# Down products of a feed-forward with the weights held and the tokens moving, in a fused two-block fp32 kernel

## The chip, the cores and the metric

One core of one Trainium2 chip runs the whole program. The metric is the device time of one execution in microseconds (us). The kernel before takes 2676.83 us, the median of three runs (2676.19 to 2676.96).

## The reference

The program computes two transformer-like blocks in fp32 on 256 tokens of width 1024. The first block has two layers; each has a feed-forward, a mixer, a second feed-forward and a gated projection ("ple"). The second block has two layers of attention with a mixture of experts. The change lies in the four feed-forwards of the first block:

```python
def half_ffn(x, g, w1, w3, w2):
    return x + 0.5 * swiglu(rmsnorm(x, g), w1, w3, w2)

def swiglu(h, w1, w3, w2):            # h: 256 x 1024, w1 and w3: 1024 x 2816, w2: 2816 x 1024
    return (jax.nn.silu(h @ w1) * (h @ w3)) @ w2
```

## The kernel before, in words

The program keeps `x` in SBUF with features on the partitions: `XC[:, k, t]` is feature tile k (8 tiles of 128) and token t. Weights stream from HBM through `ring`, 12 slots of 8 KB per partition. SyncE (SP) issues all these loads in one fixed order, and before each it waits for `w_used` of the slot that it will overwrite. TensorE gives a slot free by adding an increment to a later product: slots wait in the list `held`, and `mm` (L678) or `turn` (L687) takes one from its end for each product that carries no other signal. Everything is ordered by hand: each engine has one program of its own, with semaphores between them.

A feed-forward `f` (0 to 3) computes both matrix products by the seven-product scheme (Strassen and Winograd): operands are cut into 2 x 2 quadrants, and seven quadrant products replace eight. The sums and differences of quadrants are made by VectorE.

- The up products run over six groups g. Tokens (128 of them) are the stationary operand, up to 512 weight columns the moving one. The gated hidden values are turned (`turn_quadrant`) so that the hidden features lie on the partitions, in `HT`.
- The down products (`down(n, js)`, L1005 to L1044) contract over 11 tiles of 128 hidden features per quadrant, taken as j = 0 to 5 (two tiles each, the last one tile). For each of the products n = 1 to 7 and each tile, one `mm` has `left` = 128 hidden features x 128 tokens as stationary operand, and `right` = 128 hidden features x 512 output features of w2 (or a difference of w2 quarters in `TA` = SX or `TB`) as moving operand. The result has tokens on the partitions. It gathers in a PSUM bank of its own over all j.
- In the trace one fp32 `mm` appears as two MATMUL records (and two LDWEIGHTS records); a turn appears as one of each. So 77 products in `down` are 154 records.
- The end of a feed-forward: the last products are 1, 2, 6, 7, 4, 5, 3, each for j = 4 and 5. VectorE (L2475 to L2513) adds the banks into four quadrants c11, c21, c22, c12 of the area `SG`, with a signal `c_out` for each. These have tokens on partitions, so `turn_output` (L1059) has TensorE turn each quadrant by four turns into a bank: 11 behind product 7, 21 behind product 5, 22 and 12 behind product 3. `add_x` (L2486) then adds half of the bank to `x` with one `scalar_tensor_tensor`.
- After feed-forward 0 and 2 TensorE does a piece of modulation (a product with 128*32 tiles, weights from the ring), then the column sum of the norm (`late_sum`, which needs the squares of the new `x`: VectorE, ScalarE, VectorE), another piece of modulation, and the mixer. After feed-forward 1 it does one piece of modulation and then the gate products of ple. After feed-forward 3 it goes straight to the gate products, which wait for `x` scaled by the gain (`for_ple`, written to `H`).
- The mixers compute their wide products by the same seven-product scheme (`seven`, L774). Where `by_tokens` is false they have 128 x 128 of weights as stationary operand and 128 tokens as moving one.

Of the kernel before, what the change touches and what calls it, by code (L numbers as in the profile page):

```python
# [9 lines left out]
ALU = mybir.AluOpType  # L10
# [3 lines left out]
P = 128  # L14
# [166 lines left out]
def two_blocks(nc, T, out):  # L181

    with ExitStack() as ctx:
# [15 lines left out]
        bank = [ctx.enter_context(nc.psum_tensor(f"bank{i}", [P, 512], F32)) for i in range(8)]  # L199
# [5 lines left out]
        def area(at, *dims):  # L205

            n = int(np.prod(dims))
            assert at + n <= 19328
            v = AR[:, at:at + n]
            if len(dims) == 2:  # L210
                v = v.rearrange("p (a b) -> p a b", b=dims[1])
            if len(dims) == 3:
                v = v.rearrange("p (a b c) -> p a b c", b=dims[1], c=dims[2])
            return v
# [4 lines left out]
        def halves(b, n=S):  # L219

            return bank[b][:, :].rearrange("p (a b) -> p a b", b=n)
# [10 lines left out]
        full = [sem(f"full{i}") for i in range(8)]  # L232
# [3 lines left out]
        x_ready = sem("x_ready")  # L236
# [8 lines left out]
        def sig(name):  # L245

            if name not in named:
                named[name] = sem(name)
            return named[name]
# [29 lines left out]
        def filled(eng, name, i=None):  # L279

            b, n, step, _ = tiles[name]
            eng.wait_ge(full[b], n + 1 if i is None else n + 1 + step * i)
            return b
# [15 lines left out]
        QUAD = {"11": 0, "22": 1, "12": 2, "21": 3}  # L299
# [3 lines left out]
        SG = area(9216, 4, 512)  # L303
        TA, TB = SX[:, :], area(14336, SLOT)
        RC = area(19072, 2)

        def hidden_sums(j):

# [363 lines left out]
        def _(pe):  # L672
# [4 lines left out]
            def mm(o, lhsT, rhs, start, stop, signal=None):  # L677
                ins = pe.matmul(o, lhsT, rhs, start=start, stop=stop, skip_group_check=True)  # L678
                if signal is not None:
                    ins.then_inc(signal, 1)  # L680
                elif held:

                    ins.then_inc(w_used[held.pop()], 1)

            def turn(o, src, signal=None):
                n = src.shape[0]
                ins = pe.transpose(o, src, ident[0:n, 0:n])  # L687
                if signal is not None:
                    ins.then_inc(signal, 1)
                elif held:  # L690
                    ins.then_inc(w_used[held.pop()], 1)
# [6 lines left out]
            def fill(name, b, i=None, step=0, counted=True):  # L698


                tiles[name] = (b, fills[b], step, takes[b])
                if i is not None:
                    pe.wait_ge(free[b], takes[b] + step * i)
                elif takes[b]:
                    pe.wait_ge(free[b], takes[b])
                fills[b] += 1
                takes[b] += counted
                return b
# [166 lines left out]
            def feed_forward(f):  # L875
                if f == 3:
                    modulation_columns(7)
                first, pre = H_AT[f"ffn{f}"] - 8, f"f{f}."
                X, Y, Z, TT = half_banks(f)
# [90 lines left out]
                for g in range(6):  # L970
# [19 lines left out]
                    if g == 0:  # L990
                        column_sum()
                        if f == 0:
                            pe.wait_ge(sig("p_in"), 32)
                            for l in range(2):
                                b = fill(f"p{l}", TT[1 - l])
# [8 lines left out]
                place = {1: X[0], 2: Y[0], 6: Z[0], 7: Y[1], 5: X[1], 3: Z[1], 4: TT[1]}  # L1004

                def down(n, js):

                    b = place[n]
                    if js[0] == 0:
                        fill(f"{pre}d{n}", b, counted=n == 1)  # L1010
                    for j in js:
                        if n == 1:
                            loaded[f, "down", j] = [(s, 16 * c + 16) for s, c, _ in (loads.next() for _ in range(2))]
                        lo, hi = loaded[f, "down", j]
                        if n in (1, 2) and j % 2 == 0:
                            emptied(pe, f"{pre}t{'11' if n == 1 else '12'}{j + 1}")
                        if n in (1, 2, 3):
                            arrive(lo if n == 1 else hi)
                        if n in (3, 5, 6, 7):
                            pe.wait_ge(sig("sums"), 28 * f + 4 * j + 4 + {5: 1, 6: 2, 7: 3, 3: 4}[n])  # L1020
                        if n in (4, 5, 6, 7):
                            pe.wait_ge(sig({5: "t1", 6: "t2", 7: "t3", 4: "t4"}[n]), 12 * f + j + 7)
                        count = 1 if j == 5 else 2
                        a, h = down_half(f, j, 0), down_half(f, j, 1)
                        for k in range(count):
                            at = slice((2 * j + k) * P, (2 * j + k + 1) * P)
                            left = {1: HT[:, 0, at], 2: HT[:, 2, at], 4: HT[:, 1, at], 7: HT[:, 3, at]}.get(n)
                            if left is None:
                                left = hidden_sums(j)[:, {5: 0, 6: 1, 3: 2}[n], k * P:(k + 1) * P]
                            right = {1: a[:, k, 0], 2: h[:, k, 0], 3: h[:, k, 1], 4: h[:, k, 0], 7: a[:, k, 1]}.get(n)  # L1030
                            if right is None:
                                right = (TA if n == 5 else TB)[:, D * (j % 2) + 512 * k:D * (j % 2) + 512 * (k + 1)]
                            end = k == count - 1
                            signal = full[b] if j == 5 and end else None
                            if end and n == 2 and j < 5:
                                signal = sig("down")
                            if end and n == 4 and j < 4:
                                signal = sig("down")
                            mm(bank[b][:, :], left, right, j == 0 and k == 0, j == 5 and end, signal)
                        if n == 4 and j < 4:  # L1040
                            held.extend(s for s, _ in loaded[f, "down", j])

# [13 lines left out]
                    for n in (1, 2, 6, 7, 5, 3, 4):  # L1056
                        down(n, (j,))

                def turn_output(q, b):  # L1059

                    pe.wait_ge(sig("c_out"), 4 * f + ("11", "21", "22", "12").index(q) + 1)
                    fill(f"{pre}x{q}", b, counted=False)
                    for k in range(4):
                        turn(bank[b][:, k * P:(k + 1) * P], SG[:, QUAD[q], k * P:(k + 1) * P], full[b] if k == 3 else None)

                down(1, (4, 5))
                down(2, (4, 5))
                down(6, (4, 5))
                down(7, (4, 5))
                turn_output("11", TT[0])  # L1070
                down(4, (4, 5))
                down(5, (4, 5))
                turn_output("21", place[1])
                down(3, (4, 5))
                for j in (4, 5):
                    held.extend(s for s, _ in loaded[f, "down", j])
                turn_output("22", 1)
                turn_output("12", 2)


            def stay_awake(b, v, count, name=None):

# [15 lines left out]
            for g in range(2):  # L1098
                for t in range(2):
                    b = fill(f"x{t}{g}", 4 + 2 * g + t, counted=False)  # L1100
# [976 lines left out]
        def _(dve):  # L2077
# [14 lines left out]
            def stt(o, a, s, b, op0, op1):  # L2092
                return dve.scalar_tensor_tensor(out=o, in0=a, scalar=s, in1=b, op0=op0, op1=op1)
# [172 lines left out]
            def feed_forward(f, after):  # L2266
                pre = f"f{f}."
# [47 lines left out]
                def hidden(q, g):  # L2315

                    n, t = PAIRS[g // 2][1], int(q[0]) - 1
                    if q == "12":
                        emptied(dve, f"{pre}xd{g - 1}")
                        b = filled(dve, f"{pre}xd{g}")  # L2320
                        stt(SG[:, 2, 0:n], bank[b][:, 0:n], RC[:, 0:1], SG[:, 2, 0:n], ALU.mult, ALU.mult).then_inc(free[b], 1)
                        return
                    name, part, at = {"11": ("y", 0, 1), "22": ("z7", 2, 2), "21": ("z4", 1, 3)}[q]
                    emptied(dve, f"{pre}{name}{g}")
                    dve.wait_ge(sig("silu"), 3 * (3 * f + g // 2) + at)
                    stt(SG[:, QUAD[q], 0:n], PART[:, part, 0:n], RC[:, t:t + 1], SG[:, QUAD[q], 0:n],
                        ALU.mult, ALU.mult).then_inc(sig("hid"), 1)
# [157 lines left out]

                def add_x(q):  # L2486

                    b = filled(dve, f"{pre}x{q}")
                    t, k = int(q[0]) - 1, 4 * int(q[1]) - 4
                    xs = XC[:, k:k + 4, t * P:(t + 1) * P]  # L2490
                    stt(xs, halves(b, P), 0.5, xs, ALU.mult, ALU.add).then_inc(x_ready, 1)

                def for_ple(n):

# [811 lines left out]
        def _(act):  # L3306
# [82 lines left out]
            def feed_forward(k, after):  # L3389
# [23 lines left out]
                def silu(q, g):  # L3413

                    n, t = PAIRS[g // 2][1], int(q[0]) - 1
                    if q == "12":
                        b = filled(act, f"{pre}xd{g}")
                        f(SG[:, 2, 0:n], bank[b][:, 0:n], ACT.Silu, scale=RC[:, 0:1]).then_inc(free[b], 1)
                        return
                    name, part = {"11": ("y", 0), "22": ("z7", 2), "21": ("z4", 1)}[q]  # L3420
                    emptied(act, f"{pre}{name}{g}")
                    f(SG[:, QUAD[q], 0:n], PART[:, part, 0:n], ACT.Silu, scale=RC[:, t:t + 1]).then_inc(sig("silu"), 1)

# [6 lines left out]
                def column_root():  # L3430
# [3 lines left out]
                    emptied(act, f"norm.ffn{k}")  # L3434
                    f(RC, RC, ACT.Exp, scale=-0.5).then_inc(std_ready, 1)
                    act.wait_ge(std_ready, NORM_NO[f"ffn{k}"] + 1)
# [820 lines left out]
```

## Time and profile before

| | us |
|---|---|
| median of three runs | 2676.83 |
| the profiled execution | 2673.82 |
| its span, from the first to the last instruction | 2672.0 |
| TensorE matmul, busy | 2455.9 (92%) |
| TensorE weight load, busy | 1391.7 (52%) |
| VectorE busy | 1066.1 (40%) |
| ScalarE busy | 463.3 (17%) |
| mean granted TensorE clock | 0.963 of full speed |

The four feed-forwards end at about 222, 556, 802 and 1179 us of the span. TensorE's clock digit is 9 (90% or more) in each of the page's slices of that stretch. A start in the timeline is counted from the span's start; the length of a merged group reaches from its first start to its last end, and since matmuls are pipelined, neighbouring groups overlap. The pace of a stream is read from start to start.

### The profile page before, as it was taken

The page shows a single profiled execution, that of the slowest core. Times are in us where ns is not written, and L with a number is a line of the kernel's source. Part 1 is how long each engine was busy: PE and PEld are TensorE (multiplying, and loading weights), DVE is VectorE, ACT ScalarE, POOL GpSimd, SP SyncE. Part 2 cuts the span into 40 slices and gives each one's busy share as a digit, 9 for nine tenths or more (in the row PEclk, how much of TensorE's full clock was granted, in tenths as well). Part 3 has the DMA queues.
Part 4 walks back from the last instruction along what each step waited for, and adds up shares of the span by engine and source line. Part 5 has one row for each costly group of instructions (what it writes and reads, how often), then busy time and mean ns, then how long its engine had stood idle before and what let it go on. Part 6 is the DMA issues. An engine that isn't in the chain of part 4 may idle for free.

```text
span 2672.0 us, 27990 instructions
## 1 busy us (share of the span) xinstructions
PE 2455.9 (92%) x11251; PEld 1391.7 (52%) x11251; DVE 1066.1 (40%) x1763; ACT 463.3 (17%) x909; POOL 55.2 (2%) x73
## 2 busy tenths in 40 slices
PE   9999999999999999999999999989889998565657
PEld 5446754464548864559876643333335764221213
DVE  6455554555566654556335632111113252010102
ACT  1101411011113312112223420000002231000001
POOL 0000000000000000012001000000000000000000
PEclk9999999999999999999999999999999999777878
DMA  8457754563459554567422269999998339999998
GB/s 287 143 219 264 275 218 144 218 235 127 172 206 307 197 205 157 205 186 175 150 81 91 91 256 413 428 428 429 428 427 279 110 111 350 429 428 428 428 428 341
DMA packets 215709, 701.07 MB, mean 262 GB/s; under 512 B 14425, under 2 KB 124217, under 8 KB 189945
## 3 DMA queue, kind: packets, MB, share of 16 engines
q1 hardware_dynamic: 208160, 686.72, 67.5%
q10 hardware_dynamic: 5088, 8.33, 1.0%
q0 software_dynamic: 2352, 4.51, 0.8%
q8 instruction: 77, 1.26, 0.2%
q14 instruction: 32, 0.25, 0.0%
HBM read 695.35 MB, written 4.06 MB: 262 GB/s over the span
## 4 chain that ended last, share of the span: by engine, by line
PE 78%; DMA 17%; DVE 3%; issue 1%; ACT 0%; SPq 0%; ACTq 0%; DVEq 0%; POOL 0%
PE bank L678 76%; DMA ring<-moe_w 16%; PE bank L687 2%; DVE AR L2087 1%; DMA ring<-ada_w 1%; DMA ring<-m_w_in 0%; ACT AR L3310 0%; SPq L4048 0%; DVE AR L2090 0%; DMA AR<-vec 0%; DVE AR L2785 0%; DVE AR L3067 0%; DVE H L2090 0%; DVE AR L3182 0%; DVE AR L3066 0%
## 5 line engine op out<-in xcount | busy, mean ns | idle before, releaser
L678 PE MATMUL bank<-ring,AR 128*32 128x512 f32 (+4 forms) x3720 | 920.7, 669 | 168.6 <-DMA ring<-moe_w 161.3
L678 PEld LDWEIGHTS bank<-ring,AR 128*32 128x32 f32 (+2 forms) x3720 | 339.7, 152 | 702.6 <-issue 633.8
L3310 ACT ACTIVATE AR<-bank 128x512 f32<-128x512 f32 (+4 forms) x347 | 184.2, 539 | 1622.2 <-PE bank L678 1078.5
L678 PE MATMUL bank<-AR 128*128 128x512 f32 (+15 forms) x1476 | 397.2, 445 | 18.9 <-DVE AR L3162 7.2
L678 PE MATMUL bank<-H,ring 128*128 128x256 f32 (+3 forms) x2096 | 407.5, 358 | 1.8 <-DVE H L2090 0.8
L678 PE MATMUL bank<-ring,H 128*32 128x512 f32 (+3 forms) x1376 | 373.2, 514 | 2.8 <-DMA ring<-ada_w 1.8
L678 PEld LDWEIGHTS bank<-H,ring 128*128 128x128 f32 (+1 forms) x2096 | 342.3, 188 | 60.6 <-issue 21.7
L2087 DVE TENSOR_TENSOR AR<-AR,bank 128x512 f32<-128x512 f32 (+2 forms) x204 | 124.4, 620 | 578.8 <-PE bank L678 578.0
L678 PEld LDWEIGHTS bank<-AR 128*128 128x128 f32 (+7 forms) x1476 | 206.1, 185 | 160.2 <-issue 128.4
L678 PEld LDWEIGHTS bank<-ring,H 128*128 128x128 f32 (+1 forms) x1376 | 197.6, 168 | 151.4 <-issue 117.7
L2087 DVE TENSOR_TENSOR SX<-ring 128x1024 f32<-128x1024 f32 (+3 forms) x64 | 97.6, 1525 | 290.1 <-PE bank L678 263.4
L678 PE MATMUL bank<-SX,AR 128*128 128x512 f32 (+5 forms) x424 | 150.7, 513 | 2.5 <-ACT SX L3310 2.2
L3310 ACT ACTIVATE AR<-AR 128x512 f32<-128x512 f32 (+7 forms) x174 | 101.4, 613 | 228.7 <-DVE AR L2087 157.2
L2087 DVE TENSOR_TENSOR H<-H,bank 128x512 f32<-128x512 f32 x56 | 38.6, 689 | 209.0 <-PE bank L678 209.0
L687 PEld LDWEIGHTS bank<-cst,AR 128*128 128x128 f32 (+2 forms) x629 | 72.3, 141 | 83.4 <-issue 53.2
L687 PE MATMUL bank<-cst,AR 128*128 128x128 f32 (+2 forms) x629 | 99.3, 280 | 10.4 <-DVE AR L2087 7.2
L678 PEld LDWEIGHTS bank<-SX,AR 128*128 128x128 f32 (+2 forms) x424 | 70.5, 179 | 62.2 <-issue 48.6
L2087 DVE TENSOR_TENSOR ring<-ring 128x1024 f32<-128x1024 f32 (+3 forms) x64 | 97.3, 1520 | 13.1 <-DMA ring<-m_w_in 12.6
L2087 DVE TENSOR_TENSOR AR<-AR 128x256 f32<-128x256 f32 (+8 forms) x186 | 93.5, 531 | 20.2 <-ACT AR L3310 18.0
L2087 DVE TENSOR_TENSOR ring<-ring,AR 128x1024 f32<-128x1024 f32 (+3 forms) x48 | 77.4, 1619 | 5.0 <-PE bank L678 5.0
L2087 DVE TENSOR_TENSOR AR<-ring,SX 128x1024 f32<-128x1024 f32 (+3 forms) x48 | 77.7, 1619 | 0.1
L3310 ACT ACTIVATE AR<-bank,AR 128x512 f32<-128x512 f32 (+3 forms) x96 | 51.6, 557 | 99.2 <-PE bank L678 52.3
(154 smaller groups left out, 1135.0 us busy)
## 6 DMA issues: line engine op xcount, KB each, us to landing
ring<-moe_w SPq DMA_DIRECT2D x164, 2048.0 KB, 18.0
ring<-ffn_w SPq DMA_DIRECT2D x104, 1024.0 KB, 9.6
ring<-ada_w SPq DMA_DIRECT2D x48, 1024.0 KB, 7.4
ring<-moe_w SPq DMA_DIRECT2D x36, 1024.0 KB, 6.1
ring<-m_w_in SPq DMA_DIRECT2D x26, 1024.0 KB, 11.9
ring<-ffn_w SPq DMA_DIRECT2D x32, 768.0 KB, 7.6
ring<-even_w_in SPq DMA_DIRECT2D x24, 1024.0 KB, 7.6
AR<-moe_w SPq DMA_DIRECT2D x18, 512.0 KB, 7.2
```

What stands on the lines that cost most here:

```text
L678: ins = pe.matmul(o, lhsT, rhs, start=start, stop=stop, skip_group_check=True)
L687: ins = pe.transpose(o, src, ident[0:n, 0:n])
L2087: return dve.tensor_tensor(o, a, b, op)
L3310: return act.activation(o, i, func, **kw)
```

## The change

Each product of `down` becomes four: the 128 x 512 piece of weights is cut into four stationary operands of 128 x 128, and the 128 tokens move. The result of m = 0 to 3 goes to columns 128m to 128m + 127 of the same bank, with output features on the partitions. So the quadrants in `SG` have the layout of `XC` already: `turn_output` is gone, and `add_x` reads `SG` in SBUF where it read a bank. At the end TensorE waits for the fourth `c_out` itself, where the last turns waited for it.

```diff
+        def features_by_tile(v):
+
+            return v.rearrange("p (j n) -> p j n", n=P)
...
-                            mm(bank[b][:, :], left, right, j == 0 and k == 0, j == 5 and end, signal)
+                            for m in range(4):
+                                mm(bank[b][:, m * P:(m + 1) * P], right[:, m * P:(m + 1) * P], left,
+                                   j == 0 and k == 0 and m == 0, j == 5 and end, signal if m == 3 else None)
...
-                def turn_output(q, b):
-
-                    pe.wait_ge(sig("c_out"), 4 * f + ("11", "21", "22", "12").index(q) + 1)
-                    fill(f"{pre}x{q}", b, counted=False)
-                    for k in range(4):
-                        turn(bank[b][:, k * P:(k + 1) * P], SG[:, QUAD[q], k * P:(k + 1) * P], full[b] if k == 3 else None)
-
                 down(1, (4, 5))
                 down(2, (4, 5))
                 down(6, (4, 5))
                 down(7, (4, 5))
-                turn_output("11", TT[0])
                 down(4, (4, 5))
                 down(5, (4, 5))
-                turn_output("21", place[1])
                 down(3, (4, 5))
                 for j in (4, 5):
                     held.extend(s for s, _ in loaded[f, "down", j])
-                turn_output("22", 1)
-                turn_output("12", 2)
-
+                pe.wait_ge(sig("c_out"), 4 * f + 4)
...
-                    b = filled(dve, f"{pre}x{q}")
+                    dve.wait_ge(sig("c_out"), 4 * f + ("11", "21", "22", "12").index(q) + 1)
                     t, k = int(q[0]) - 1, 4 * int(q[1]) - 4
                     xs = XC[:, k:k + 4, t * P:(t + 1) * P]
-                    stt(xs, halves(b, P), 0.5, xs, ALU.mult, ALU.add).then_inc(x_ready, 1)
+                    stt(xs, features_by_tile(SG[:, QUAD[q], :]), 0.5, xs, ALU.mult, ALU.add).then_inc(x_ready, 1)
```

## Rows read from the trace of the kernel before

**Rows 1.** Page, part 4: the chain that ended last, by engine.

```profile
PE 78%; DMA 17%; DVE 3%; issue 1%; ACT 0%; SPq 0%; ACTq 0%; DVEq 0%; POOL 0%
```

**Rows 2.** Windows: us; busy of PE, PEld, DVE, ACT, POOL; PEclk, DMA share, GB/s.

```profile
163.00:199.00 36.00, 36.00 (x86) 15.91 (x85) 18.90 (x26) 1.77 (x2) 0.00 (x0) 1.00 0.65 236
260.00:297.00 37.00, 37.00 (x334) 37.00 (x333) 24.40 (x42) 8.99 (x19) 0.00 (x0) 1.00 0.61 230
```

**Rows 3.** Timeline (start us, us, engine, line, operation): PE, down products of feed-forward 0.

```profile
162.89 7.03 PE L678 MATMUL bank<-ring,AR 128*128 128x512 f32 x16
...
174.91 7.03 PE L678 MATMUL bank<-ring,AR 128*128 128x512 f32 x16
```

**Rows 4.** Timeline, PE: mixer products with 128 tokens moving.

```profile
259.78 3.73 PE L678 MATMUL bank<-H,ring 128*128 128x128 f32 x32
263.35 1.95 PE L678 MATMUL bank<-AR,SX 128*128 128x128 f32 x16
...
295.51 1.95 PE L678 MATMUL bank<-AR,ring 128*128 128x128 f32 x16
```

**Rows 5.** Lines by form: weight loads of the tokens-moving products, busy and mean.

```profile
L678 PEld LDWEIGHTS bank<-AR,ring 128*128 128x128 f32 x416 | 50.9, 192 | 0.8
```

**Rows 6.** Timeline, PE: end of feed-forward 0.

```profile
212.68 0.60 PE L687 MATMUL bank<-cst,AR 128*128 128x128 f32 x4
213.11 2.74 PE L678 MATMUL bank<-ring,AR 128*128 128x512 f32 x6
...
221.28 0.60 PE L687 MATMUL bank<-cst,AR 128*128 128x128 f32 x4
222.22 0.66 PE L687 MATMUL bank<-cst,AR 128*128 128x128 f32 x4 [0.34 <-DVE AR L2087]
222.81 3.64 PE L678 MATMUL bank<-ring,H 128*32 128x512 f32 x32
226.38 1.13 PE L678 MATMUL bank<-AR,cst 128*128 128x256 f32 x4
227.44 3.64 PE L678 MATMUL bank<-ring,H 128*32 128x512 f32 x32
```

**Rows 7.** Timeline, DVE: end of feed-forward 0.

```profile
221.48 0.69 DVE L2087 TENSOR_TENSOR AR<-AR,bank 128x512 f32<-128x512 f32 x1 [1.00 <-PE bank L678]
222.09 0.68 DVE L2093 SCALAR_TENSOR_TENSOR XC<-bank,XC 128x512 f32<-128x512 f32 x1
222.92 0.69 DVE L2093 SCALAR_TENSOR_TENSOR XC<-bank,XC 128x512 f32<-128x512 f32 x1
223.53 0.68 DVE L2087 TENSOR_TENSOR AR<-AR 128x512 f32<-128x512 f32 x1
```

**Rows 8.** Timeline: mixer 0's weight loads (second row within the first) and who waits.

```profile
222.58 25.82 SPq L4038 DMA_DIRECT2D ring<-m_w_in  x11
228.60 3.46 SPq L4038 DMA_DIRECT2D ring<-m_w_in  x2
239.53 1.22 DVE L2087 TENSOR_TENSOR ring<-ring 128x1024 f32<-128x1024 f32 x1 [7.17 <-DMA ring<-m_w_in]
246.76 3.69 PE L678 MATMUL bank<-ring,H 128*128 128x256 f32 x16 [0.33 <-DVE AR L2099]
```

**Rows 9.** Windows: the same loads' bandwidth (columns as in rows 2).

```profile
226.00:240.00 14.00, 14.00 (x95) 9.08 (x88) 4.57 (x11) 1.49 (x3) 0.00 (x0) 1.00 1.09 354
```

**Rows 10.** Timeline: end of feed-forward 1.

```profile
560.34 7.17 PE L678 MATMUL bank<-H,ring 128*128 128x256 f32 x32
557.89 1.14 DVE L2090 TENSOR_SCALAR H<-XC,col 128x256 f32<-128x256 f32 x4
```

**Rows 11.** Timeline, DVE: the first weights of mixer 1.

```profile
817.88 1.23 DVE L2087 TENSOR_TENSOR ring<-ring 128x1024 f32<-128x1024 f32 x1 [5.41 <-DMA ring<-m_w_in]
828.22 1.23 DVE L2087 TENSOR_TENSOR ring<-ring,SX 128x1024 f32<-128x1024 f32 x1 [0.71 <-PE bank L678]
```

**Rows 12.** Timeline: end of feed-forward 3.

```profile
1183.15 4.15 PE L678 MATMUL bank<-H,ring 128*128 128x256 f32 x18 [0.84 <-DVE H L2090]
```

## The prediction, made before the changed kernel was run

> **What bounds the kernel now.** First the page's chain, by engine: 78% of the span is TensorE's own work, 17% DMA [rows 1]. Then windows on the stretch that is changed: in 163 to 199 us, inside the down products of feed-forward 0, TensorE is busy 36.00 of 36.00 us at granted clock 1.00 (the 2.4 GHz level), and VectorE only 18.90 us [rows 2]. So in the down products every nanosecond per record counts, and VectorE's work there is covered. Then the timelines of the four ends, where the engines hand over to each other. The expert stages further on wait for DMA, but their loads are released by TensorE's progress, so I let a delay of the first block pass through to the end in full.
>
> **Change 1: one product becomes four.** Before, one round of j takes 28 records of 128x512 (7 products, 2 tiles, 2 records), and two rounds start at 162.89 and 174.91 us [rows 3]: 12.02 / 28 = 429.3 ns a record. A feed-forward has 77 products = 154 records, 66.11 us.
>
> The new form is already in this trace: mixer products with 128x128 weights held and 128 tokens moving, with H or AR moving and ring or SX held. From 259.78 to 295.51 us there are 320 records: 20 products of 16 (three parts of seven products, the last one's end left out; rows of x32 are two products): 35.73 / 320 = 111.66 ns a record, equal in rows of all three operand pairs (1.79 us per 16) [rows 4]. VectorE was busier there than it is in the down products (24.40 of 37 us) and the clock was 1.00 [rows 2], so I expect neither contention nor a clock loss that this pace doesn't contain. Waits stand between these products too, without a visible gap. A feed-forward now has 616 such records: 68.78 us. Cost: 68.78 - 66.11 = +2.67 us for each of four, +10.7 us. Four narrow records cost 446.6 ns where a wide one cost 429.3: about 4 ns each beyond a quarter of the wide one.
>
> The weight load hides so far: a load lasts 192 ns [rows 5], but its successor starts each 111.66 ns, overlapped. The Trainium skill ("TensorE: Matmul & The Clock Gate", section "Back-to-back issue gap") speaks against this change: in a stream of load and matmul pairs it gives some 81 ns at 128 columns and 131 ns at 512, so four narrow ones would cost 2.5 times a wide one. By that the down products would grow by some 97 us in each feed-forward, as an estimate from that page. The trace shows 1.04 times, and the measured rows decide.
>
> **Change 2: the turns go.** I take T = the end of product 3's records on TensorE (221.28 in feed-forward 0). Turn 11 takes 212.68 to 213.11, 0.43 us, all on the path [rows 6]; turn 21 lies likewise between products 5 and 3. So T moves by 2.67 - 0.87 = +1.80 us in each feed-forward. Product 3 comes sooner behind product 5 by some 0.3 us; VectorE's idle time before its last sum, 1.00 us [rows 7], covers that in feed-forwards 0 and 2, and in 1 and 3 (where it scales x in between) it is about used up, which I count as 0.
>
> Behind T, before: turn 22 at 221.28, a wait for the last sum c12, turn 12 at 222.22, next product at 222.81 = T + 1.53 [rows 6]. After: TensorE waits for the same sum, so it goes on at T + 0.94, 0.59 us sooner. What is behind this new wait on TensorE's queue is the modulation or the gate products. What each end makes of it:
>
> - Feed-forward 1: behind its modulation the gates start at 560.34, with the last H begun at 557.89 and written in 1.14 us [rows 10]. The gates don't wait, and 0.59 us sooner (559.75 on this scale) they still don't. Gain 0.59 in full: net 1.80 - 0.59 = +1.21.
> - Feed-forward 2: its end repeats the pattern of rows 6, where the norm's sum at 226.38 comes 5.10 us after T; modulation alone, which there takes from 222.81 to the sum at most 3.57 us, would be done by T + 4.5 if it began at T + 0.94. The sum therefore hangs on VectorE, whose chain starts from c12 as before. It gains only the gap between the two last adds to x, 222.92 - 222.09 - 0.60 = 0.23 us, which was the wait for turn 12 (0.60 is the step between such adds without a wait, as 222.92 to 223.53) [rows 7]. Net 1.80 - 0.23 = +1.57. The mixer's weights come a little later (below), but VectorE had them at 817.88 and next waited for TensorE at 828.22 [rows 11], so there are some microseconds of slack.
> - Feed-forward 3: the gates stop at 1183.15 for H [rows 12]. That is written behind the adds to x, and c12, which begins this chain, isn't sooner; a scaling of x lies between c12 and the adds there, in which turn 12 was done, so no gap goes as in 2. Net +1.80 (+1.57 if one does).
> - Feed-forward 0: here DMA sets the end. SP's first load for mixer 0 goes out at 222.58, for it needs the slot that is released last, and that is on the first record of turn 12. From then the loads are saturated at 354 GB/s until VectorE gets its weights at 239.53, and TensorE waits for what VectorE makes of them at 246.76 [rows 6, 8, 9]. After the change the four releases fall to the first four modulation products. In the second piece of modulation, from 227.44, the third such product released a load at 228.60, 1.16 us behind the start [rows 6, 8], and four products run abreast (128*32 each), so the fourth is done with it. So the load goes out at about T + 0.94 + 1.17 = T + 2.11 where it was T + 1.30: 0.81 us later. The queue is full from there on, so mixer 0 is late by that. Net 1.80 + 0.81 = +2.61.
>
> Sum: 2.61 + 1.21 + 1.57 + 1.80 = **+7.2 us**.
>
> **Change 3: add_x reads SBUF.** No row shows a scalar_tensor_tensor of this size from SBUF. The nearest: tensor_tensor of 128x512 takes 0.69 us with a bank operand and 0.68 without, and scalar_tensor_tensor with a bank 0.68 [rows 7]. I take 0. Bounds: 16 adds, of which the last two of each end can be on the path; at 0.05 us either way (the spread over such rows is 0.01) -0.4 to +0.4 us. The Trainium skill ("VectorE: DVE Perf Modes", the section on the TRN2 errata) has a table in which a PSUM source costs 62 cycles more than an SBUF one. By it each add would save some 0.065 us, about 0.3 us in all at the three ends where adds lie on the path; rows 7 show no such difference.
>
> The extra non-signalling products inside `down` also release the up slots sooner; DMA isn't what TensorE waits for in there (0.65 DMA share in rows 2), so nothing is gained.
>
> The profiled execution took 2673.82 us, span 2672.0. I expect 2673.8 + 7.2 = 2681.0 for a like one. The median of the runs lies 3.0 us above that execution (0.11%), so the median becomes 2676.8 + 7.2 = **2684.0 us** (+0.27%). About 0.2%, 5.4 us, is what a measurement of this kernel can tell from no change.
>
> **Rivals.**
>
> A. Not slower: the narrow pace is that of the array alone. The turns show it: four in 0.43 us, 107.5 ns each [rows 6], a quarter of a wide record (107.3). The 4 ns more of rows 4 would be something of the mixers (their operands or the two addresses that alternate), and absent in `down`. Then +10.7 falls to 0 and the sum is 7.2 - 10.7 = -3.5 us: 2673.3 us. It decides at 109 ns: with 7.2 us from 616 x 4 = 2464 records, the time is unchanged at 111.66 - 2.9 = 108.7 ns. For it: the turns stand in the same stage. Against: their weight load is a transpose's and shorter, and rows 4 have exactly the shapes and places of the new form.
>
> B. The loads stop hiding: many more pairs in a row, and each record costs its load, 192 ns [rows 5]. (192 - 111.66) x 2464 = +198 us: about 2882 us. Against: 320 pairs in a row in rows 4 without a gap. This is the direction of the skill's rule above.
>
> C. Mixer 0 isn't held up further by its loads, because the release isn't what I think: its net is then 1.80, the sum +6.4 us, 2683.2 us. This only shades the forecast. In the other direction, if mixer 1's or ple's loads have less slack than I read, up to 0.8 us at each of two more ends and the lost 0.59 and 0.24: about +9.6 us, 2686.4 us.
>
> **How the numbers follow.** Forecast with its shades (C included) 0.84: own range 2682.3 to 2686.5. A, with a pace anywhere from 107.3 to 110, 0.12: 2673 to 2680. B 0.02. Something else, 0.02, to either side. The range 2679.0 to 2687.0 takes in the forecast's case and part of A. Slower by over 0.2% (above 2682.2): 0.80 of the forecast's 0.84, and B: 0.82. Within 0.2%: what is left of the forecast and nearly all of A, 0.15. Faster by over 0.2%: 0.03.
>
> **What would show it.** In the profile after: rows of x32 and more with 128x128 at 111.7 ns a record in the down products; a round of j in 112 x 111.66 = 12.51 us where it was 12.02; the modulation after feed-forward 0 some 0.94 us behind product 3's end; first m_w_in load 1.17 us behind the modulation's start; TensorE's start at 246.76 moved by 2.6 us; the ends of feed-forwards further apart by 2.6, 3.8, 5.4 and 7.2 us. The prediction is wrong if the narrow pace isn't 111.7 (A, B), if the clock drops in the down products, or if the expert stages start later but end no later.

## The result and the profile after

The changed kernel takes 2683.81 us, the median of nine runs (2682.62 to 2688.49), against 2676.83 before (nine runs, 2675.65 to 2678.37, but for one of 5110.45): ratio 1.0033, 95% interval [1.0024, 1.0042]. A later run of the same kernel gave 2684.04 against 2677.0, 1.0027 [1.0016, 1.0037]. So it is slower by some 7 us, and 2684.0 was forecast.

The profiled execution is one of the slower ones: 2688.2 us, span 2686.4, which is 14.4 us more than the profiled execution before. About half of that is lost elsewhere than at the four feed-forwards and what is behind them, and one has to take it out before the steps can be read. The page after:

```profile
PE 2462.6 (92%) x13035; PEld 1543.9 (57%) x13035; DVE 1066.2 (40%) x1763; ACT 463.5 (17%) x909; POOL 53.5 (2%) x73
...
L682 PE MATMUL bank<-AR,ring 128*128 128x128 f32 (+3 forms) x2256 | 270.2, 280 | 0.0
```

1784 MATMUL records more: 4 x (616 - 154 - 16) = 1784. VectorE's busy time is unchanged. The weight load's share went from 52% to 57%.

The down products in the timeline of TensorE, and a window on them (columns as in rows 2):

```profile
164.83 7.31 PE L682 MATMUL bank<-AR,ring 128*128 128x128 f32 x64
171.98 1.95 PE L682 MATMUL bank<-AR 128*128 128x128 f32 x16
173.76 1.95 PE L682 MATMUL bank<-AR,ring 128*128 128x128 f32 x16
175.55 1.95 PE L682 MATMUL bank<-AR,SX 128*128 128x128 f32 x16
177.34 7.31 PE L682 MATMUL bank<-AR,ring 128*128 128x128 f32 x64
```

```profile
165.00:201.00 36.00, 36.00 (x324) 36.00 (x324) 18.62 (x25) 1.77 (x2) 0.00 (x0) 1.00 0.60 221
```

A round of j, 112 records, takes 177.34 - 164.83 = 12.51 us where it took 12.02 [rows 3]: 111.7 ns a record, the pace of [rows 4]. The clock stayed at 1.00, the 2.4 GHz level.

The end of feed-forward 0, TensorE and then VectorE, to be held against [rows 6, 7]:

```profile
222.00 2.84 PE L682 MATMUL bank<-AR,ring 128*128 128x128 f32 x24
225.63 3.64 PE L682 MATMUL bank<-ring,H 128*32 128x512 f32 x32 [0.78 <-DVE AR L2082]
229.47 1.13 PE L682 MATMUL bank<-AR,cst 128*128 128x256 f32 x4 [0.20 <-DVE AR L2082]
```

```profile
224.88 0.69 DVE L2082 TENSOR_TENSOR AR<-AR,bank 128x512 f32<-128x512 f32 x1 [0.67 <-PE bank L682]
225.49 1.29 DVE L2088 SCALAR_TENSOR_TENSOR XC<-AR,XC 128x512 f32<-128x512 f32 x2
226.69 0.69 DVE L2082 TENSOR_TENSOR AR<-AR 128x512 f32<-128x512 f32 x1
```

T, the end of product 3, is 222.00 + 24 x 0.1117 = 224.68. TensorE goes on at T + 0.95 and reaches the norm's sum at T + 4.79 (5.10 before), behind a wait for VectorE of 0.20. The two last adds to x run without a gap from SBUF, two in 1.29 us.

The next table gives how much later the same VectorE instruction starts than in the profile before, at places between the stages. `again` is a second profile of the changed kernel (span 2681.1).

| later than before, us | after | again |
|---|---|---|
| start-up, until 59 us | 1.59 | 1.67 |
| last sum of feed-forward 0 | 3.40 | 3.48 |
| in mixer 0, 301 us | 2.73 | 3.28 |
| start of feed-forward 1, 393 us | 4.90 | 2.48 |
| start of feed-forward 2, 600 us | 6.12 | 3.70 |
| in mixer 1, 910 us | 8.65 | 6.46 |
| last sum of feed-forward 3 | 10.46 | 8.28 |
| second block, 1300 us | 13.95 | 9.34 |
| near the end, 2661 us | 14.4 | 9.1 |

The steps at the four feed-forwards with what is behind each: 2.73 - 1.59 = 1.14, 6.12 - 4.90 = 1.22, 8.65 - 6.12 = 2.53 and 10.46 - 8.65 = 1.81, together 6.7 us (in `again` 1.61, 1.22, 2.76, 1.82, together 7.4). The other steps are of three kinds. One is a wait of TensorE for the ada weights (of a modulation at the end of mixer 0), which ends with a load: it was 1.85 us before and is 2.33 in after and 1.05 in `again`, where 0.80 of the 1.61 us is so given back (3.28 to 2.48 in the table). The second is the clock: windows of after, and then of `again` at the same kind of place (columns as in rows 2):

```profile
20.00:27.00 7.00, 4.68 (x8) 2.19 (x9) 6.96 (x7) 0.00 (x0) 0.00 (x0) 0.76 1.07 314
321.00:327.00 6.00, 4.80 (x32) 1.57 (x32) 5.44 (x8) 4.47 (x5) 0.00 (x0) 0.72 1.10 349
1256.00:1262.00 6.00, 5.75 (x30) 4.47 (x31) 2.03 (x6) 2.42 (x5) 0.14 (x1) 0.72 0.70 221
```

```profile
321.00:327.00 6.00, 5.53 (x41) 2.88 (x42) 5.07 (x8) 4.93 (x6) 0.00 (x0) 1.00 1.10 350
1253.00:1259.00 6.00, 5.67 (x38) 4.68 (x39) 3.81 (x9) 2.36 (x5) 0.23 (x1) 1.00 0.72 220
```

In three places the granted clock fell for a while to the 1.2 GHz level: at start-up, behind a wait of 2.33 us for the ada weights, and behind one of 2.46 us for GpSimd. Some 1.6 us is lost at start-up and 1.7 us at each of the other two. The one at start-up is in six of the ten profiles of this study, of kernels with narrow and with wide products; in the profile before it happens to be missing.

The third kind is GpSimd. Its small transfers behind feed-forward 3, first before, then after, with TensorE's row at the end:

```profile
1180.81 4.35 POOL L3986 DMA_DIRECT2D AR<-na_rpb  x2 [0.29 <-POOL AR L3983]
1195.61 4.30 POOL L3986 DMA_DIRECT2D AR<-na_rpb  x2 [10.45 <-issue]
1209.24 4.31 POOL L3986 DMA_DIRECT2D AR<-na_rpb  x2 [9.34 <-issue]
1222.02 4.30 POOL L3986 DMA_DIRECT2D AR<-na_rpb  x2 [8.47 <-issue]
...
1235.08 2.87 POOL L3992 COPY AR<-AR 32x56 f32<-32x56 f32 x3 [6.73 <-DMA AR<-hot]
```

```profile
1191.27 4.36 POOL L3981 DMA_DIRECT2D AR<-na_rpb  x2 [0.29 <-POOL AR L3978]
1206.28 4.30 POOL L3981 DMA_DIRECT2D AR<-na_rpb  x2 [10.65 <-issue]
1221.29 4.31 POOL L3981 DMA_DIRECT2D AR<-na_rpb  x2 [10.72 <-issue]
1237.84 4.31 POOL L3981 DMA_DIRECT2D AR<-na_rpb  x2 [12.24 <-issue]
...
1255.08 1.06 POOL L3987 COPY AR<-AR 32x56 f32<-32x56 f32 x3 [10.90 <-DMA AR<-hot]
...
1256.25 1.09 PE L682 MATMUL bank<-AR 32*56 32x256 f32 x16 [2.46 <-POOL AR L3987]
```

From the first transfer to the copies it was 54.3 us and is 63.8 us, and TensorE now waits at the end of it. From 1300 us to the end little changes: the step over the whole second block behind that is +0.5 and -0.2 us, and between -1.5 and +1.3 us in the nine profiles taken after the one of before. So the delay of the first block did pass through, as the prediction took it to.

### The profile page after: what moved, and what is told of

Same layout as the page of the kernel before. It is cut to its first block, busy times and chain, and to the rows that moved or that the text cites. A ratio compares the mean times of both kernels' runs of the same rounds, so it can differ in the third digit from the quotient of the medians.

```text
span 2686.4 us, 31539 instructions
## 1 busy us (share of the span) xinstructions
PE 2462.6 (92%) x13035; PEld 1543.9 (57%) x13035; DVE 1066.2 (40%) x1763; ACT 463.5 (17%) x909; POOL 53.5 (2%) x73
## 4 chain that ended last, share of the span: by engine, by line
PE 75%; DMA 17%; DVE 3%; issue 2%; POOL 1%; ACT 1%; SPq 0%; ACTq 0%; DVEq 0%
PE bank L682 73%; DMA ring<-moe_w 16%; PE bank L691 2%; DVE AR L2082 1%; POOL AR L3981 1%; DMA ring<-ada_w 1%; DMA ring<-m_w_in 0%; ACT AR L3305 0%; DMA AR<-hot 0%; SPq L4043 0%; DVE AR L2085 0%; DMA AR<-vec 0%; SPq L4033 0%; DVE AR L2780 0%; DVE XC L2088 0%
## 5 line engine op out<-in xcount | busy, mean ns | idle before, releaser
L682 PE MATMUL bank<-ring,AR 128*32 128x512 f32 (+4 forms) x3280 | 725.5, 678 | 169.4 <-DMA ring<-moe_w 162.1
L682 PEld LDWEIGHTS bank<-ring,AR 128*32 128x32 f32 (+2 forms) x3280 | 256.0, 147 | 605.4 <-issue 536.6
L682 PE MATMUL bank<-AR 128*128 128x128 f32 (+14 forms) x1740 | 399.0, 402 | 21.2 <-DVE AR L3157 7.2
L682 PEld LDWEIGHTS bank<-AR 128*128 128x128 f32 (+6 forms) x1740 | 230.9, 186 | 143.0 <-issue 111.0
L682 PE MATMUL bank<-AR,ring 128*128 128x128 f32 (+3 forms) x2256 | 270.2, 280 | 0.0
L682 PEld LDWEIGHTS bank<-AR,ring 128*128 128x128 f32 (+2 forms) x2256 | 259.6, 190 | 6.6 <-issue 1.0
L682 PE MATMUL bank<-SX,AR 128*128 128x512 f32 (+5 forms) x336 | 109.7, 492 | 2.5 <-ACT SX L3305 2.2
L691 PE MATMUL bank<-cst,AR 128*128 128x128 f32 (+2 forms) x565 | 89.0, 280 | 10.1 <-DVE AR L2082 5.9
L682 PE MATMUL bank<-AR,SX 128*128 128x128 f32 x736 | 89.4, 275 | 1.1 <-ACT AR L3305 1.1
L682 PEld LDWEIGHTS bank<-AR,SX 128*128 128x128 f32 x736 | 85.7, 192 | 1.3 <-issue 1.3
```

## The experiments

Each expectation was on record before its run. Medians are given beside that of the kernel before in the same session (2677.0 us, 24 runs, for `again`, `narrow_only`, `no_turns` and `early`; 2675.8 us, 17 runs, for the other four).

**again**, the changed kernel unaltered.

> The changed kernel, unaltered, for a second profile. Its nine runs fall into two groups, five at 2682.6 to 2683.8 us and four at 2686.7 to 2688.5; the profiled one (2688.2) is of the upper group. Theory 1: the upper group is an execution in which TensorE's granted clock fell to its lower level for 3.41 us behind a wait (at 322 us, behind 2.33 us for ada weights, and at 1257 us, behind 2.46 us for GpSimd), 1.7 us lost each time; a profile of a run near 2683 has at least one of the two less, and its ends of feed-forwards still shift by about 1.1, 1.2, 2.5 and 1.8 us. Rival: the upper group is slower everywhere, and a run near 2683 has smaller shifts at the feed-forwards themselves.

Median 2684.04 us (eight runs, 2681.69 to 2688.57). The profile (span 2681.1) has neither of the two later dips, and its steps at the feed-forwards are those of the table, so theory 1 stands for them. But "two groups" doesn't: with eight more runs the values fill the gap between them. Runs of the kernel before, too, lay between 2674.2 and 2680.2. Dips and waits that come or not in each execution would give such a spread; two profiles of this kernel can't show more.

**narrow_only**, change 1 alone:

```diff
-                            mm(bank[b][:, :], left, right, j == 0 and k == 0, j == 5 and end, signal)
+                            for m in range(4):
+                                mm(bank[b][:, m * P:(m + 1) * P], right[:, m * P:(m + 1) * P], left,
+                                   j == 0 and k == 0 and m == 0, j == 5 and end, signal if m == 3 else None)
```

> The kernel before with the narrow products alone: 128x128 of weights held, 128 tokens moving, and the turns kept, which here turn a quadrant that is in the layout of x already (so x gets it turned). Theory 1: 616 records at 111.66 ns per feed-forward in place of 154 at 429.3: +2.67 us each, +10.7 us, about 2687.5 us, plus up to 3 us where a wait or a clock dip follows. Rival: the narrow pace costs less in down than in the mixers and part of what was measured for the whole change lies in the new end; then well below 2684.

Median 2687.94 us (five runs), +10.9 us, ratio 1.0042 [1.0027, 1.0056]. The last sum of each feed-forward comes 2.68, 2.69, 2.68 and 2.68 us later from the start of that feed-forward; 2.67 was worked out.

**wide_cut**, the kernel before with the tokens still held, but cut into four:

```diff
+                            for m in range(4):
+                                mm(bank[b][:, m * P:(m + 1) * P], left, right[:, m * P:(m + 1) * P],
+                                   j == 0 and k == 0 and m == 0, j == 5 and end, signal if m == 3 else None)
```

> The kernel before with each wide product cut into four along the moving operand: the same 128 tokens held four times, 128 of the outputs moving each time, everything else as before. Theory 1: a record with 128 moving columns takes 111.66 ns whichever operand is held, so each feed-forward ends 2.67 us later, as in the run with the narrow products alone: about 2687.5 us. Rival: the 4 ns beyond a quarter of a wide record come from holding w2, that is from loading new weights each time; then the pace here is nearer to 107.3 ns and the time nearer to 2677.

Timeline of TensorE in this kernel, one round of j and the start of the next:

```profile
164.75 7.31 PE L678 MATMUL bank<-ring,AR 128*128 128x128 f32 x64
171.90 1.95 PE L678 MATMUL bank<-AR 128*128 128x128 f32 x16
173.69 1.95 PE L678 MATMUL bank<-ring,AR 128*128 128x128 f32 x16
175.47 1.95 PE L678 MATMUL bank<-SX,AR 128*128 128x128 f32 x16
177.26 2.96 PE L678 MATMUL bank<-ring,AR 128*128 128x128 f32 x25
```

112 records in 12.51 us, 111.7 ns each, and 2.68 us a feed-forward. The profiled run took 2684.83 us; the median of three runs, 2690.67 us (2684.83 to 2692.3), ratio 1.0052 [1.0036, 1.0068], lies above the 2687.5 expected, and three runs are too few to read closer. So the cost of change 1 is that of records with 128 columns, whichever operand is held; that w2 is now the held one costs nothing by itself. What the 4 ns are stays open: the four turns of [rows 6] have 128 columns too and took 107.5 ns each.

**no_turns**, changes 2 and 3 alone, with wide products:

```diff
-                            for m in range(4):
-                                mm(bank[b][:, m * P:(m + 1) * P], right[:, m * P:(m + 1) * P], left,
-                                   j == 0 and k == 0 and m == 0, j == 5 and end, signal if m == 3 else None)
+                            mm(bank[b][:, :], left, right, j == 0 and k == 0, j == 5 and end, signal)
```

> The changed kernel with wide products again (128 tokens held, 512 outputs moving) and no turns: VectorE adds the quadrants to x as they lie, so the turning is left out. Theory 1 (parts add up): the shifts measured at the four ends of the changed kernel less 2.67 us each: 1.13, 1.15, 2.52, 1.81 become -1.5, -1.5, -0.2, -0.9, together -4.1 us, about 2672.7 us. If the release of the last slots were what sets mixer 0 (as the prediction had it), its end gives -0.1 where theory 1 gives -1.5, and the sum is about -2.7 us, 2674.1 us.

Median 2674.0 us (ten runs), -3.0 us, ratio 0.9987 [0.9978, 0.9997]. The last sums come 0.88 us sooner in every feed-forward (0.87 worked out). With what is behind them the steps are +0.35, -1.46, +0.14 and -0.87 us. The second, third and fourth are as expected to within 0.4 us. The first, +0.35, is neither's number but far nearer to the rival's -0.1 than to theory 1's -1.5: mixer 0's weights reached VectorE 19.28 us behind the last sum (18.05 before, below), and TensorE waited 1.87 us for what VectorE makes of them (0.33 before). -0.88 + 1.23 = +0.35: here the weights set the end, and they came later, as the prediction had it. The median, too, is the rival's (2674.1) and not theory 1's (2672.7), though the interval, -5.9 to -0.8 us, holds both. The two parts measured alone add up to 10.9 - 3.0 = 7.9 us, for 7.0 of the whole, which such intervals can't tell apart.

**early**, the changed kernel with the last four slots released sooner:

```diff
                 down(7, (4, 5))
+                held.extend(loaded[f, "down", j][0][0] for j in (5, 4))
                 down(4, (4, 5))
                 down(5, (4, 5))
-                down(3, (4, 5))
-                for j in (4, 5):
-                    held.extend(s for s, _ in loaded[f, "down", j])
+                down(3, (4,))
+                held.append(loaded[f, "down", 4][1][0])
+                down(3, (5,))
+                held.append(loaded[f, "down", 5][1][0])
```

> The changed kernel with the last four ring slots released sooner: the two first-half slots behind product 7, the second-half slot of j = 4 inside product 3, so the first loads of the next stage go out 2 to 9 us sooner. Theory 1 (new): mixer 0 gains nothing, since there the load that VectorE waits for is released by the second piece of modulation; mixer 1 gains the 1.1 us for which TensorE waited behind its weights; and the loads behind feed-forward 3 meet GpSimd's small transfers less, so TensorE's 2.5 us wait for GpSimd and the clock dip behind it (1.7 us) go where they were: median 2680 to 2682.5 us, upper group gone. Rival (the prediction's view of mixer 0): also 0.8 us or more gained there. Second rival: earlier loads collide with GpSimd's transfers more, and the upper group stays.

Median 2681.85 us (ten runs), ratio to before 1.0016 [1.0007, 1.0026]: 2.2 us less than `again`, though the two intervals overlap. Mixer 1's step is 1.46 us where it was 2.53 and 2.76, mixer 0's 0.92 where it was 1.14 and 1.61, and TensorE waits 0.7 us for ScalarE where it waited for GpSimd. So each of the three places gains. Mixer 0's part is more than theory 1 gave it (nothing) and less than the rival did: 0.22 us from after, 0.69 from `again`. But theory 1's reason is refuted: the weights came 3.4 to 3.9 us sooner behind the last sum (below), though the load that VectorE waits for, the fifth, went out at the same 6.80 us behind it. It stands in a full queue, and the four before it went out sooner. TensorE then didn't wait for them at all, so its own work is what is left of the step. The runs still spread to 2684.84 us; "upper group gone" did not come true.

Mixer 1 shows what the release does. First ScalarE's copy of a bank and TensorE's row behind it in the kernel before; then VectorE's first row that waits for weights and the same two rows, in after and in `early` (without the copy):

```profile
827.75 0.36 ACT L3310 ACTIVATE AR<-bank 128x256 f32<-128x256 f32 x1
828.26 2.02 PE L678 MATMUL bank<-AR,SX 128*128 128x128 f32 x16
```

```profile
826.53 1.23 DVE L2082 TENSOR_TENSOR ring<-ring 128x1024 f32<-128x1024 f32 x1 [6.44 <-DMA ring<-m_w_in]
...
834.40 0.31 ACT L3305 ACTIVATE AR<-AR 128x8 f32<-128x8 f32 x2 [18.79 <-DVE AR L2082]
836.19 0.31 ACT L3305 ACTIVATE AR<-AR 128x8 f32<-128x8 f32 x2 [1.48 <-DVE AR L2085]
836.40 0.36 ACT L3305 ACTIVATE AR<-bank 128x256 f32<-128x256 f32 x1
...
836.91 2.02 PE L682 MATMUL bank<-AR,SX 128*128 128x128 f32 x16 [1.11 <-ACT AR L3305]
```

```profile
818.75 1.22 DVE L2084 TENSOR_TENSOR ring<-ring 128x1024 f32<-128x1024 f32 x1 [0.84 <-DMA ring<-m_w_in]
...
833.67 2.02 PE L682 MATMUL bank<-AR,SX 128*128 128x128 f32 x16
```

ScalarE's copy of a bank stands in its program behind four tiny operations of 8 columns, these wait for VectorE, and VectorE waits for the weights. TensorE needs the copy: it starts 0.51 us behind the copy's start both before (828.26 - 827.75) and after (836.91 - 836.40).

**rpb_short**, the changed kernel with less for GpSimd to fetch:

```diff
-                for h in range(8):
+                for h in range(2):
                     pool.dma_start(RPBT[0:31, 7 * h:7 * h + 7], ...
...
-                pool.wait_ge(hot_in, 16 * 12)
+                pool.wait_ge(hot_in, 16 * 6)
```

> The changed kernel, in which GpSimd fetches the position bias of two heads in place of eight (six are left out), behind feed-forward 3. Theory 1: in the changed kernel GpSimd's small transfers run beside the next stage's weight loads, end at 1252 to 1255 us and hold TensorE up by 1.7 to 2.5 us, where before it was 0.7 us for ScalarE; with fewer of them that wait is 0.7 us again, and a clock dip behind it goes too: median 2681.5 to 2683 us. Rival: the wait behind GpSimd is scatter of these two profiles, and the median stays at 2684.

In the profile GpSimd is done at 1210 us, TensorE waits 0.7 us for ScalarE, and between 1241 and 1300 us nothing is lost (3.49 us in after, 1.06 in `again`). But the median, 2683.53 us (six runs, ratio 1.0032 [1.0019, 1.0044]), shows no gain. That the transfers set this wait is shown; that it costs the typical run anything is not, and the range of 2681.5 to 2683 was missed.

**early_f3**, the early releases at the end of feed-forward 3 alone (the same lines under `if f == 3`).

> The changed kernel with the last four ring slots released sooner at the end of feed-forward 3 alone. Theory 1: GpSimd's transfers end sooner (52 us from their start as in the run with all four ends early, not 61 to 64), TensorE's wait there is 0.7 us, while mixer 1 still waits behind its weights (shift of some 2.5 us over feed-forward 2): median 2682 to 2683 us. Rival: the gain of the run with early releases was mixer 1's alone; then GpSimd's stretch stays above 60 us here and the median at 2684.

Median 2683.69 us (five runs), 1.0035 [1.0021, 1.0049]. In the profile GpSimd's stretch is 50.6 us to the copies, TensorE's wait there 0.7 us; TensorE still waits 1.10 us in mixer 1 and its step is 2.51 us. The sooner release shortens GpSimd's stretch: it is 50.6 to 51.2 us in the three kernels that have it (early, early_f3, before_early) and 54.3 to 63.8 in the others that fetch all. But the late release alone doesn't make it 63: no_turns has it too, and there the stretch is 57.2 us and the wait 0.66; narrow products with the old release (narrow_only, wide_cut) have 55.3 and 55.8. Only both together (after 63.8, `again` 63.3) gave the long one, and why stays open. As with rpb_short the median doesn't show a gain, and my range for it (2682 to 2683) was missed.

**before_early**, the same releases in the kernel before.

> The kernel before with the last four ring slots released sooner at the end of each feed-forward. Theory 1: there is little to gain, since TensorE waited 0.33 us at 246.8 us behind mixer 0's weights and not at all in mixer 1 and behind GpSimd: within 0.5 us of before, 2676 to 2677 us. Rival: what the early release gave the changed kernel (2.2 us) it gives here too: 2674.8 us, a version faster than both.

Median 2675.01 us (ten runs), 0.9997 [0.9987, 1.0007]: no difference that can be told. Against the 2675.8 of its session that is -0.8 us; the interval, -3.5 to +1.9 us, holds theory 1's half a microsecond and the rival's 2.2. Its profile speaks for theory 1: mixer 0's step is -0.57 us (the wait of 0.33 us is gone), mixer 1's is 0.0, though VectorE had the weights 3.9 us sooner there. This is the best version of the study that computes all, and it isn't shown to beat the kernel before.

## Why the prediction was right, by its steps

**The narrow pace.** Right: 111.7 ns a record in after, narrow_only and wide_cut; +2.68 us per feed-forward for 2.67. Rival A would have had 107.3 and rival B 192 ns. Neither came.

**The turns on the path, and T.** Right: -0.88 us for -0.87 in no_turns, and T later by 3.40 - 1.59 = 1.81 us (1.80). TensorE went on at T + 0.95 (0.94).

**Feed-forward 1 and 3.** +1.22 for +1.21, and +1.81 for +1.80.

**add_x from SBUF.** Right: 1.29 us for two, 1.28 before in feed-forwards 1 and 3, where they also ran without a gap. So an add from SBUF isn't shorter by the 0.065 us that the prediction named as another reading (for two adds at three ends that would have been 0.39 us in all, not 0.3).

**Feed-forward 0.** Expected +2.61, measured +1.14 and +1.61 (1.50 in rpb_short, 1.56 in early_f3). That the weights set this end was right: in each of these four the step is the shift of the last sum, 1.81, and that of the weights behind it, for instance 1.81 - 0.21 = 1.60 in `again`. The release came where I put it: the first load goes out 0.85 us later from the last sum (0.81). The step that failed is "The queue is full from there on, so mixer 0 is late by that": it takes all else in the queue to be as before. How long behind the last sum VectorE got its weights, and when a packet of the queue q8, which the page calls instruction, began to run on the same 16 DMA engines (below: a fetch):

| us behind the last sum | mixer 0 | fetch there | mixer 1 |
|---|---|---|---|
| before (wide, old release) | 18.05 | 11.55 | 16.89 |
| before_early (wide, early release) | 16.06 | 11.58 | 12.97 |
| no_turns (wide, late release) | 19.28 | 11.84 | 17.91 |
| narrow_only, wide_cut (old release) | 16.77, 16.58 | 15.27, 15.18 | 17.01, 17.06 |
| after, again, rpb_short, early_f3 (late release) | 17.37, 17.84, 17.73, 17.79 | 18.42, 18.44, 18.58, 18.42 | 17.60, 17.84, 17.41, 17.59 |
| early | 13.93 | 18.46 | 12.00 |

The DMA rows of the page, before and after, and those of the DMA view of the kernel before, window 232.9:234.3, in which the fetch of mixer 0 begins (233.03):

```profile
q8 instruction: 77, 1.26, 0.2%
q8 instruction: 91, 1.49, 0.2%
```

```profile
q1 hardware_dynamic: 482, 0.48, 104.3%
q8 instruction: 1, 0.02, 5.1%
```

Such a fetch is one packet of 16 KB, 1.15 us long here. By the landings in the trace the mixer's loads of 1 MB come 3.0 us apart once the queue is full, but for one step in each of the ten profiles, which lies at the fetch or just behind it. VectorE waits for the fifth load. In the three profiles with wide products the long step is in front of that: the fourth load (in before_early the fifth) lands 4.5 us behind the one before it (11.60 to 16.15 in no_turns), so the weights are 1.5 us late. With 128-column products the fetch comes 3.6 to 7 us later from the last sum, and the long step (3.5 to 4.2 us) is behind the fifth load. So the weights come 0.85 us later by the release and 1.5 us sooner by the fetch: -0.65, for the -0.2 to -0.7 us measured. The place is not chance: it is the same to 0.02 us in after and `again`. The changed kernel makes 14 fetches more (91 for 77), and the prediction had no term for where they fall. No run moved the fetch alone, so it is read from ten traces and not tested. With wide products, where the fetch stays, the prediction's view holds: no_turns against before, +1.23 us for 0.81; among narrow ones the late release costs 0.6 to 1.3 us.

How much of this step reaches the end is a further matter: the later wait for the ada weights gave back 0.80 us of it in `again` and 0.1 in early_f3, and a dip followed it in after.

**Feed-forward 2.** Expected +1.57, measured +2.53 and +2.76 (2.33 in rpb_short, 2.51 in early_f3). The step that failed is "so there are some microseconds of slack" for mixer 1's weights. It looked at VectorE's own next wait [rows 11] and not at ScalarE, whose bank copy hangs on VectorE's small operations. There the slack was none: TensorE's row starts 0.51 us behind that copy already in the profile before. The weights came 0.5 to 1.0 us later behind the last sum in the four profiles with the late release, and that came through in full: 1.82 + 0.71 = 2.53 in after. The 0.23 us that the adds to x were to gain didn't count, since the weights set the end. The prediction had named less slack here as a shade of rival C, at up to 0.8 us.

These two errors, -1.0 to -1.5 and +1.0 to +1.2 us, nearly cancel: 6.7 and 7.4 us for 7.2. That was luck, and the median hit to 0.2 us owes something to it and to more luck: the wait for ada weights and GpSimd's (-0.80 and +1.06 us in `again`) had no term, and medians of the same kernel before differ by 1 us between sessions.

**Not foreseen.** GpSimd's wait at the head of the second block, and the clock dips behind waits. With the dip at start-up, which isn't the change's, they are about half of the 14.4 us of the profiled execution; on the median they show little.

## What to carry to other kernels

A change of the held and the moving operand is first a change of record width: price it by a stream of the new shape in the same trace (here 4 ns per 128-column record beyond a quarter of a 512-column one, 10.7 us over 2464 records), then set the removed work against that with only what lies on the path (the 16 turns of an end gave 0.9 to 1.5 us in feed-forwards 1 and 3, and nothing in 0 and 2 of no_turns, where the next wait was for weights that their removal made later). A removed instruction may also have been the one that gave a buffer free: ask for each release what now carries it. A change in the number of instructions also moves the fetches of instructions: where loads saturate the queue, look in the rows of the DMA queues whether one falls in front of the load that is waited for (here 1.5 us). And slack has to be read on every engine that stands between the arrival and the bound one, not on the one that waits first.

## What the runs showed of the hardware

A stream of pairs with 128 moving columns ran at 111.7 ns with the held operand changing each time and with it staying the same (wide_cut). Its weight load row was busy 36.00 of 36.00 us and still no more than those 4 ns a record stand beside a quarter of a wide one.

Beside a fetch of instructions (one packet of 16 KB of queue q8, 1.1 us long) one landing step of saturated 1 MB loads was 3.5 to 4.6 us in place of 3.0 in mixer 0, in all ten profiles.

At the wait for ada weights in mixer 0, TensorE stood for 2.3, 2.3, 2.4 and 2.0 us (after, narrow_only, rpb_short, early) and the granted clock fell to the 1.2 GHz level behind it, with some 1.7 us lost; behind 1.9 us and less (five profiles) it did not, and behind 2.3 us in wide_cut neither. So a wait that grows by half a microsecond may cost another 1.7, in some executions and not in others.
